# Reading the DeltaNet sample state with the state as the stationary operand

**Profile.** The page is one execution under the profiler, slowest core; times in us unless marked ns, Lnnn a source line. Parts: engine busy times, 40 slices in busy tenths (PEclk is TensorE's granted clock), DMA queues, the critical chain, the costliest instruction groups (busy, mean ns, idle before and its releaser), DMA issues.

```text
span 2739.0 us, 56392 instructions
## 1 busy us (share of the span) xinstructions
PE 2691.5 (98%) x23844; PEld 2554.6 (93%) x23844; DVE 1352.1 (49%) x1684; ACT 1021.9 (37%) x1168; POOL 241.3 (9%) x150
## 2 busy tenths in 40 slices
PE   8999999999999999999999999999999999999997
PEld 8999999976699999999999999999657999999997
DVE  5333338655676533333653333567456655333336
ACT  5333223412553333332343332334236524333223
POOL 0111000331000011100001100013310000111000
PEclk9999999999999999999999999999999999999999
DMA  4222232277422222222322222322873222222221
GB/s 147 92 92 78 95 129 93 73 245 257 150 85 86 93 92 92 87 85 89 108 93 92 92 79 84 123 95 96 279 244 104 93 93 90 91 92 82 85 97 65
DMA packets 119534, 303.81 MB, mean 111 GB/s; under 512 B 14946, under 2 KB 25186, under 8 KB 118882
## 3 DMA queue, kind: packets, MB, share of 16 engines
q1 hardware_dynamic: 119394, 301.79, 32.3%
HBM read 290.30 MB, written 11.44 MB: 110 GB/s over the span
## 4 chain that ended last, share of the span: by engine, by line
PE 93%; DVE 3%; ACT 2%; DVEq 2%; issue 1%; DMA 0%; SPq 0%; ACTq 0%; POOLq 0%
PE ps L616 70%; PE ps L664 13%; PE ps L831 2%; PE ps L923 1%; PE ps L989 1%; ACT sc L1231 1%; PE ps L904 1%; PE ps L717 1%; PE ps L1129 1%; DVEq L1800 0%; PE ps L712 0%; PE ps L971 0%; DVEq L2006 0%; PE ps L942 0%; PE ps L735 0%
## 5 line engine op out<-in xcount | busy, mean ns | idle before, releaser
L616 PE MATMUL ps<-Hh,whi 128*128 128x260 f32 x3440 | 692.9, 283 | 12.1 <-DVE Hl L1726 10.6
L616 PE MATMUL ps<-Hl,whi 128*128 128x260 f32 x3440 | 691.0, 282 | 0.0
L616 PE MATMUL ps<-Hh,wlo 128*128 128x260 f32 x3440 | 690.0, 282 | 0.0
L1231 ACT ACTIVATE whi<-raw 128x2048 fp32r<-128x2048 f32 (+2 forms) x225 | 396.0, 1760 | 780.6 <-PE ps L616 671.0
L1660 DVE TENSOR_TENSOR wlo<-raw,whi 128x2048 fp32r<-128x2048 f32 (+2 forms) x213 | 444.1, 2085 | 292.3 <-ACT whi L1231 292.2
L616 PEld LDWEIGHTS ps<-Hh,whi 128*128 128x128 f32 x3440 | 529.1, 189 | 13.3 <-issue 11.5
L616 PEld LDWEIGHTS ps<-Hl,whi 128*128 128x128 f32 x3440 | 531.1, 189 | 0.0
L616 PEld LDWEIGHTS ps<-Hh,wlo 128*128 128x128 f32 x3440 | 530.2, 189 | 0.0
L1231 ACT ACT_TABLE_LOAD x163 | 209.1, 1283 | 306.3 <-PE ps L616 233.4
L1660 DVE TENSOR_TENSOR ta<-ps,R 128x520 f32<-128x520 f32 x88 | 61.6, 700 | 475.8 <-PE ps L616 474.7
L616 PE MATMUL ps<-Gh,whi 128*128 128x260 f32 x1408 | 283.7, 283 | 0.0
(11 more groups left out here) (280 smaller groups left out, 2907.2 us busy)
## 6 DMA issues: line engine op xcount, KB each, us to landing
raw<-in_ffn_up SPq DMA_DIRECT2D x176, 512.0 KB, 4.3
raw<-in_ffn_down SPq DMA_DIRECT2D x128, 352.0 KB, 3.1
kb<-in_cache_k SPq DMA_DIRECT2D x128, 256.0 KB, 3.7
kb<-in_cache_v SPq DMA_DIRECT2D x128, 256.0 KB, 3.9
raw<-in_w_in SPq DMA_DIRECT2D x56, 512.0 KB, 4.5
raw<-in_w_gate SPq DMA_DIRECT2D x32, 512.0 KB, 4.8
raw<-in_w_ab SPq DMA_DIRECT2D x16, 512.0 KB, 4.5
raw<-in_w_o SPq DMA_DIRECT2D x16, 512.0 KB, 4.5
```

Of the source, the lines that this page charges most:

```text
L616: last = nc.tensor.matmul(ps[:, bank + 2 * m + c, 0:HT], w, x[:, k0 + k, c * HT:(c + 1) * HT], start=starts and k == 0 and n == 0, stop=st ...
L1231: return nc.scalar.activation(out, in_, func, **kw)
```

**Old kernel.**

| | before |
|---|---|
| median of 3 runs | 2737.29 us (2737.18 to 2741.01) |
| the profiled execution: time | 2741.01 us |
| the profiled execution: span | 2739.0 us |
| TensorE busy | 2691.5 us (98%) |
| VectorE busy | 1352.1 us (49%) |
| ScalarE busy | 1021.9 us (37%) |
| granted TensorE clock, mean | 0.997 |
| the chain that ended last, TensorE | 93% |

**Computes.**

```python
def delta_recurrent(q, k, v, g, beta, s0):
    """Per-token gated delta rule: S <- a S; S <- S + beta k (v - S^T k)^T; o = S^T q."""
    def step(S, xs):
        q_t, k_t, v_t, g_t, b_t = xs
        S = S * jnp.exp(g_t)[..., None, None]
        u = v_t - jnp.einsum('bhk,bhkv->bhv', k_t, S)
        S = S + jnp.einsum('bhk,bhv->bhkv', k_t * b_t[..., None], u)
        o = jnp.einsum('bhk,bhkv->bhv', q_t, S)
        return S, o
```

**Patch.**

`state_read` takes the state itself as the stationary operand, one 128x128 block for each sequence and head, and moves the two columns k and q of `dq` past it. Its result is already in columns, so `dqz`, `srow`, `state_spread`, `state_copy`, `state_back` and their semaphore steps are gone, and `state_new` reads its columns from PSUM. The read is called in four pieces, one for each sequence, that stand between key products and inverse steps; for group 0 they begin ahead of `invert_first(0)`, and `own_score` comes after `invert_first(1)`.

```diff
-                def state_read(b):
-
-                    pe.wait_ge(st_load[b], L * 16 + 16)
-                    pe.wait_ge(s_dve.sem, s_dve.at(f"z{b}", L))
-                    if b:
-
-                        pe.wait_ge(s_dve.sem, s_dve.at("o03", L))
-                    else:
-                        pe.wait_ge(d_act.sem, d_act.at("vt3", L))
-                    for s in range(4):
-                        for h in range(H):
-                            o = P * s + 32 * h
-                            last = nc.tensor.matmul(ps[32 * h:32 * h + 32, 3, 384:512], dqz[:, o:o + 32], st[b][:, s, h * P:(h + 1) * P],
-                                                    start=s == 0, stop=s == 3)
-                    last.then_inc(s_pe.on(f"q{b}", L), 1)
-
-                def state_back(b):
-                    pe.wait_ge(s_dve.sem, s_dve.at(f"q{b}", L))
-                    last = tr(ps[:, 3, 384:512], srow[:, :])
-                    if b == 0:
-                        last = nc.tensor.matmul(ps[:, 3, 32:64], ones, qk[:, :, :].rearrange("p s h -> p (s h)"), start=True, stop=True)
-                    last.then_inc(s_pe.on(f"r{b}", L), 1)
+                def state_read(b, s):
+                    if s == 0:
+                        pe.wait_ge(st_load[b], L * 16 + 16)
+                        if b:
+
+                            pe.wait_ge(s_dve.sem, s_dve.at("o03", L))
+                        else:
+                            pe.wait_ge(s_dve.sem, s_dve.at("cols", L))
+                            pe.wait_ge(d_act.sem, d_act.at("vt3", L))
+                    for h in range(H):
+                        o = 2 * (s * H + h)
+                        last = nc.tensor.matmul(ps[:, 3, o:o + 2], st[b][:, s, h * P:(h + 1) * P], dq[:, 4 * b + s, h, :],
+                                                start=True, stop=True)
+                    if s == 3:
+                        if b == 0:
+                            last = nc.tensor.matmul(ps[:, 3, 32:64], ones, qk[:, :, :].rearrange("p s h -> p (s h)"), start=True, stop=True)
+                        last.then_inc(s_pe.on(f"r{b}", L), 1)
...
                 key(0)
+                state_read(0, 0)
                 invert_first(0)
                 key(1)
+                state_read(0, 1)
+                key(2)
+                state_read(0, 2)
+                invert_first(1)
                 own_score()
-                state_read(0)
-                key(2)
-                invert_first(1)
-                state_back(0)
+                state_read(0, 3)
                 key(3)
...
                     elif l == 3:
-                        state_read(1)
+                        state_read(1, 0)
                     invert_low(l, 1)
...
                         state_outer(0, 0)
+                    elif l == 3:
+                        state_read(1, 1)
                     invert(l, 0)
...
                     elif l == 3:
-                        state_back(1)
+                        state_read(1, 2)
...
                     if l < LV - 1:
                         key(3 * l + 3)
+                    if l == 3:
+                        state_read(1, 3)
                     invert(l, 1)
...
-                def state_spread(b):
-                    if b == 0:
-                        dve.wait_ge(d_pe.sem, d_pe.at("vt3", L))
-                        V.memset(dqz[:, :], 0.0)
-                        dve.drain()
-                    for s in range(4):
-                        x = dqz[:, P * s:P * (s + 1)].rearrange("p (h c) -> p h c", c=32)
-                        last = V.tensor_copy(x[:, :, 2 * s:2 * s + 2], dq[:, 4 * b + s, :, :])
-                    last.then_inc(s_dve.on(f"z{b}", L), 1)
-
-                def state_copy(b):
-                    dve.wait_ge(s_pe.sem, s_pe.at(f"q{b}", L))
-                    V.tensor_copy(srow[:, :], ps[:, 3, 384:512]).then_inc(s_dve.on(f"q{b}", L), 1)
-
                 def state_new(b):
                     dve.wait_ge(s_pe.sem, s_pe.at(f"r{b}", L))
-                    skq = ps[:, 3, 384:512].rearrange("p (h c) -> p h c", c=32)[:, :, 0:8].rearrange("p h (s a) -> p s h a", a=2)
+                    skq = ps[:, 3, 0:32].rearrange("p (s h a) -> p s h a", s=4, h=H)
```

More of the change, by code:

```diff
@@ L252, in hybrid_trunk @@
         S, Sd, vn = hr.sb("S", [P, 2, H, P]), hr.sb("Sd", [P, H, P]), hr.sb("vn", [P, 2, 2 * P])
-        srow = hr.sb("srow", [P, P])
         assert hr.at <= raw_at
@@ L264, in hybrid_trunk @@
         vtok = at("vtok", [P, 2, SEQ], F32, tb_at)
-        dqz = at("dqz", [P, SEQ], F32, g_at + 8 * T * 4)
         bkm = at("bkm", [16, 4, P], F32, g_at + (8 + 3) * T * 4)
@@ L370, in hybrid_trunk @@
         d_pool = track("d_pool", " ".join(f"m{l}0 m{l}1" for l in range(LV)))
-        s_pe = track("s_pe", " ".join(f"q{b} r{b} t{b} o{b}0 o{b}1 o{b}2 o{b}3" for b in range(2)))
-        s_dve = track("s_dve", "cols " + " ".join(f"z{b} q{b} u{b} x{b} m{b} o{b}0 o{b}1 o{b}2 o{b}3" for b in range(2)))
+        s_pe = track("s_pe", " ".join(f"r{b} t{b} o{b}0 o{b}1 o{b}2 o{b}3" for b in range(2)))
+        s_dve = track("s_dve", "cols " + " ".join(f"u{b} x{b} m{b} o{b}0 o{b}1 o{b}2 o{b}3" for b in range(2)))
         s_pool = track("s_pool", "a0 a1")
-        q_pe = track("q_pe", "k0 k1 own " + " ".join(f"k{j}" for j in range(2, 16)) + " p " + " ".join(f"v{j}" for j in range(16)) + " so")
+        q_pe = track("q_pe", " ".join(f"k{j}" for j in range(3)) + " own k3 " + " ".join(f"k{j}" for j in range(4, 16)) + " p " + " ".join(f"v{j}" for j in range(16)) + " so")
         q_dve = track("q_dve", "qz own k0 max c pz o")
@@ L2062, in _ @@
                     keys(p)
-                state_spread(0)
                 level(0, 0)
-                state_copy(0)
                 level(0, 1)
@@ L2075, in _ @@
                         state_add(0, 2)
-                    if l == 3:
-                        state_copy(1)
                     if l < LV - 1:
@@ L2083, in _ @@
                         state_add(0, 3)
-                        state_spread(1)
                     elif l == 3:
```

**Forecast.** TensorE was taken as the bound; each read's 3.0 us added less 1.19 us removed gave +1.8 us, +7.3 us for four, taken as +8 us: 2745.3 us, range 2740.5 to 2749 us.

**Outcome.** Run time went up by 0.51%.

| | before | after |
|---|---|---|
| median | 2738.21 us (5 runs, 2737.18 to 2741.01) | 2751.82 us (5 runs, 2750.61 to 2753.79) |
| ratio | | 1.0051, 95% interval 1.0039 to 1.0063 |
| span of the profiled execution | 2739.0 us | 2749.5 us |
| TensorE busy | 2691.5 us | 2704.5 us |
| VectorE busy | 1352.1 us | 1349.4 us |

The kernel became 13.6 us slower. In 33 more executions of the kernel before, beside the experiments, it took 2736.84 to 2742.38 us with medians of 2739.56 and 2740.29 us; four more of the changed kernel took 2752.27 to 2754.14 us. By the medians of all these runs the loss is 12 to 13 us.

The account below looks back on a forecast made before the run.

Parts of the forecast that it names:

- What bounds the stretch: Layer 0, around both reads: TensorE bounds the kernel, waiting once, 0.4 us for VectorE's Uz.
- VectorE's dropped work: The memset, copies and srow copy: they were under other work, so dropping them gives nothing back.
- the new order of waits: state_read(0, 0) ahead of invert_first, r1 one key product later: waits should be met already, VectorE having slack.
- What is removed: TensorE, each read: the old 32 instructions, 0.93 us, and the transpose behind, 0.26 us; together 1.19 us.
- What is added: TensorE, each read: 32 full weight loads at 94 ns, 3.0 us; up to 3.8 us at 119 ns.
- The edges: Four pieces between key products, a change of shape at each edge: reason to take +8 us, not +7.3 us.
- The strongest way to end not slower: Full loads at the 64-column price, 32 in 1.90 us: +0.7 us each read, +2.8 us in all, 2740 us.

**Why the prediction was wrong: the price of a full fp32 weight load, and the clock.**

The main cause of the slowdown is TensorE's time for the loads. A read of four sequences' states is 32 instructions, each with its own load of 128 fp32 columns. They start 111 ns apart in the trace, and a read, cut into four pieces, takes 3.92 us. The old read with its transpose took 1.19 us. The chain from the first key product to the first kcd product, which holds two reads, grew by 5.75 us in layer 0 and by 4.98 us in layer 1 (5.6 us without an idle gap of 0.60 us in the trace before). That is about 11 us of the 13.6 us between the medians. Two experiments show that it is the width of the load: with 64 of the 128 columns loaded the loads started 58 ns apart, a group of 8 instructions fell from 0.98 to 0.56 us and the kernel to 2744.7 us, while with 32 moving columns in place of 2 the group went to 1.01 us and the kernel stayed at 2752.21 us. The Trainium skill, page "TensorE: Matmul & The Clock Gate", section "LDWEIGHTS (loading the stationary operand)", puts a load at its columns divided by 1.2, in ns: 107 ns for 128 and 53 ns for 64. The 111 and 58 ns between load starts agree nearly; a single load is 192 or 137 ns long in the trace.

**What bounds the stretch: right.** TensorE waited once, 0.4 us, in the kernel before and once, 0.4 us, after. No wait was gained or lost there, so VectorE's dropped work gave nothing back and the new order of waits cost nothing.

**What is removed: right.** The prediction took off 0.93 us of read and 0.26 us of transpose for each of four. The second read of a layer, for which it took the same, was 0.87 us.

**What is added: the term that was mis-sized.** The prediction took 94 ns for each instruction, 3.0 us for a read, with 119 ns as the upper end; the trace after has 0.98 us for 8, 122.5 ns each. It got 94 ns by a line through two groups of the kernel before, 119 ns with 32 moving columns and 99 ns with 8, and read the difference as the moving columns' price. The 99 ns were an artefact: the chain counts a group from the end of what ran before it, and that group's loads had begun under the matmuls ahead, 0.27 us before its piece starts. Its loads span 0.97 us for 8, just as the new reads' do, and in both groups they start 111 ns apart. Moving columns cost about 4 ns for thirty. With 3.92 us per read the sum is 4 x 2.73 = +10.9 us, 2748.2 us on the 2737.29 us known then. That is still inside the predicted range, which ended at 2749 us. The rest of the way to 2751.82 us is mostly the clock, told below; 0.9 us of it is that the kernel before had a median of 2738.21 us with two more runs.

**The edges: right in kind and size, with a larger effect missed.** The prediction rounded +7.3 us up to +8 us for the cutting into pieces. Uncut and at the full clock, a read took 3.66 us, so the edges cost 0.26 us a read, 1.0 us in all. But with the pieces put together, at the old read's place, the kernel took 2757.77 us, 6 us more. In its profiled execution TensorE's clock fell to 0.5 during or within 1.5 us behind all four reads, and from the first key product on its two mixers took 3.6 us longer; another 1.9 us lay ahead of them. Cut and spread out was the faster form here; whether the cutting or the place made it so was not tested apart.

**The clock: missing from the sum.** The kernel before has a stretch at the lower level (1.2 GHz) behind the mixer's inverse, 3.4 us in each layer. After the change it lasted 6.8 us in the profiled execution, and the same work from the first kcd product on took 1.55 us longer in each layer, 3.1 us in all. The prediction put the clock at nothing. So the measured loss is the loads' 11 us and what the clock adds; since the runs of the kernel before alone lie between 2736.84 and 2742.38 us, the clock's share of the median is only known as 1 to 3 us. It does not need the new reads' shape: with key products issued twice in their place, the same long stretch appeared in both layers. It goes with the delay: it was long in six of eight places where the work from the first key product to the first kcd product took 64.4 us or more, and short wherever that took less. What decides its length there stays open. The Trainium skill, page "TensorE: Matmul & The Clock Gate", section "Part 1: The HAM clock gate (the "warmup" mystery)", has the clock follow how busy TensorE was shortly before; here it fell although the matmul row had been busy without a break: 10.00 of 10.00 us from 645 us on ahead of the fall at 655.4 us after the change, and 10.00 of 10.00 us from 585 us on ahead of the first fall with the pieces put together.

**The strongest way to end not slower: it failed on the width.** The prediction's case for no loss let the full loads run at the price of 64-column loads, 59 ns. With 64 columns truly loaded the loads did start 58 ns apart, and a group of 8 took 0.56 us with its edge; with 128 columns it was 111 ns and 0.98 us.

**What to carry to other kernels.**

When a matmul has few moving columns, cost it by its stationary operand: count instructions (two for an fp32 matmul), times the spacing of the loads of that width, here 111 ns for 128 columns and 58 ns for 64. Keeping the small operand stationary and moving the big one was 3.3 times cheaper here (1.19 against 3.92 us), with its copy off the critical path and its transpose included. Take such a spacing from the rows of the weight loads, not from a piece of the chain, which leaves out what ran under the piece before. In the one pair of kernels that compares it, such loads in pieces between other matmuls were 6 us faster than together.

**What the runs showed of the hardware.**

- TensorE's granted clock fell without any wait of TensorE. With thirty-two full loads with 2 moving columns in a row (3.66 us at the full clock) it fell to 0.5 during them or within 1.5 us behind them in 4 of 4 places. With the same loads cut into four groups of 8 between other matmuls it fell there in none of 4 places of the changed kernel's profiled execution and in none of 2 with group 0 alone changed, but in one of 2 with group 1 alone changed. A fall of 3.4 us inside the mixer cost about 1.55 us, and one of 6.8 us about twice that.
- The spacing of fp32 loads goes by their columns: 111 ns for 128, with 2, 8 or 32 columns moving, and 58 ns for 64 with 2 moving. A group of 8 shows it less clearly (0.98 and 0.56 us), as about 0.1 us of each is its edge.
- The first product of the kernel, with the same code, took 9.03 us in one execution and 11.39 us in another, at a granted clock of 1.00 in both. Two traces should be compared stretch by stretch, since such a start moves the span by as much as a small change does.
